# Reordering the first four tiles of a hybrid retention layer: earlier input norm, later keys, fewer filler matmuls

**Profile.** How to read it: one execution, slowest core, us unless ns; L and a number is a source line. 1 busy time by engine, 2 the same in 40 slices (tenths; PEclk the granted TensorE clock), 3 DMA queues, 4 the chain that set the end, 5 groups by cost and what they waited for, 6 DMA issues and landing times.

```text
span 3081.9 us, 48597 instructions; the slowest of 8 cores (3069.4 to 3081.9 us)
## 1 busy us (share of the span) xinstructions
PE 3042.6 (99%) x15023; PEld 1413.7 (46%) x15023; DVE 1350.0 (44%) x2963; ACT 1166.0 (38%) x1908; POOL 1148.1 (37%) x1110
## 2 busy tenths in 40 slices
PE   9999999999999999999999999999999999999998
PEld 4444444444444444444444444444444444444443
DVE  5862235426255261543616345163551625536132
ACT  6664644434244241432423334332342324423242
POOL 3542224415144261542505335152441514425042
PEclk9999999999999999999999999999999999999999
DMA  9997897868768586885868769677686877857564
GB/s 287 234 270 243 275 255 208 256 182 235 209 192 237 173 236 202 215 234 175 238 192 231 211 179 248 176 232 208 191 232 183 235 204 194 244 165 216 173 188 157
DMA packets 457177, 663.70 MB, mean 215 GB/s; under 512 B 326112, under 2 KB 334560, under 8 KB 437472
## 3 DMA queue, kind: packets, MB, share of 16 engines
q1 hardware_dynamic: 448480, 656.40, 73.6%
q0 software_dynamic: 8448, 4.20, 1.5%
HBM read 526.80 MB, written 60.82 MB: 191 GB/s over the span
## 4 chain that ended last, share of the span: by engine, by line
PE 91%; DMA 4%; SPq 2%; DVE 1%; issue 1%; ACT 1%; POOL 0%; DVEq 0%; POOLq 0%; ACTq 0%
PE psF L818 28%; PE psF L803 27%; PE psM L722 25%; PE psM L751 7%; PE psM L834 2%; DMA ringM<-mw 1%; SPq L1412 1%; PE psF L722 1%; DMA ktok<-qk 1%; DMA xst<-w_ple 1%; SPq L1448 1%; PE psF L751 0%; PE psM L773 0%; PE psM L790 0%; DMA xb<-x 0%
## 5 line engine op out<-in xcount | busy, mean ns | idle before, releaser
L803 PE MATMUL psF<-A,ringF 128*128 128x512 bf16 x4096 | 922.2, 379 | 1.1 <-ACT ringF L943 1.1
L818 PE MATMUL psF<-ringF,hT 128*128 128x512 bf16 x4096 | 891.4, 379 | 1.9 <-ACT ringF L940 1.9
L722 PE MATMUL psM<-ringM,A 128*128 128x512 bf16 x3776 | 868.9, 380 | 8.8 <-DMA ringM<-mw 3.7
L818 PEld LDWEIGHTS psF<-ringF,hT 128*128 128x128 bf16 x4096 | 400.7, 98 | 485.6 <-issue 2.8
L803 PEld LDWEIGHTS psF<-A,ringF 128*128 128x128 bf16 x4096 | 397.4, 98 | 467.4 <-issue 2.0
L722 PEld LDWEIGHTS psM<-ringM,A 128*128 128x128 bf16 x3776 | 366.2, 98 | 442.0 <-issue 17.3
L1264 POOL TENSOR_TENSOR nst<-nst,mhalf 128x1 f32<-128x1 f32 x256 | 152.7, 598 | 1013.9 <-DVE nst L1057 966.5
L926 ACT ACTIVATE xsb<-xb 128x1024 bf16<-128x1024 f32 x198 | 207.8, 1050 | 814.3 <-DVE xb L1188 774.4
L993 ACT ACTIVATE fsc<-psF 128x512 f32<-128x512 f32 x512 | 301.1, 592 | 550.3 <-PE psF L803 524.1
L1239 POOL TENSOR_TENSOR hT<-fsc 128x512 bf16<-128x512 f32 x256 | 267.6, 1045 | 386.8 <-ACT fsc L993 386.2
L1188 DVE TENSOR_TENSOR xb<-xb,psF 128x512 f32<-128x512 f32 x144 | 98.5, 687 | 670.4 <-PE psF L818 668.8
(11 more groups left out here) (141 smaller groups left out, 2195.6 us busy)
## 6 DMA issues: line engine op xcount, KB each, us to landing
ringF<-fw SPq DMA_DIRECT2D x460, 512.0 KB, 4.3
ringM<-mw SPq DMA_DIRECT2D x142, 1024.0 KB, 6.4
xb<-x SPq DMA_DIRECT2D x64, 512.0 KB, 6.1
out<-xb SPq DMA_DIRECT2D x62, 512.0 KB, 6.7
xst<-x SPq DMA_DIRECT2D x56, 512.0 KB, 6.2
fw<-ringF SPq DMA_DIRECT2D x32, 512.0 KB, 6.4
hT<-w_mix SPq DMA_DIRECT2D x16, 512.0 KB, 8.0
rot<-ROT SPq DMA_DIRECT2D x15, 512.0 KB, 6.0
```

The source lines that it names most:

```text
L722: m = e.matmul(ps, A[:, a, k, b * 128:(b + 1) * 128], w[:, k, :], start=k == 0, stop=k == 7)
L803: m = e.matmul(ps, w[:, k, i % 2 * 128:(i % 2 + 1) * 128], A[:, aslot("Tw", t), k, :], start=k == 0, stop=k == 7)
L818: m = e.matmul(ps, self.hT[:, f0 + k, b * 128:(b + 1) * 128], w[:, k, :], start=begins and k == 0, stop=ends and k == 3)
```

**Timings so far.**

| what | value |
|---|---|
| time, median of 3 runs | 3084.16 us (3081.99 to 3086.16) |
| the profiled execution's own time | 3083.68 us |
| its span, slowest core | 3081.9 us (cores 3069.4 to 3081.9) |
| TensorE busy | 3042.6 us, 99% |
| VectorE, ScalarE, GpSimd busy | 44%, 38%, 37% |
| chain of waits, share by TensorE | 91% |
| chain of waits, share by DMA | 4% |

**Reference program.**

```python
h = rmsnorm(x, g_mix)
q, k, v, g, u, sv = split(h @ w_in)                    # 6 x 512 columns
q, k = rotary(q), rotary(k) * 128 ** -0.5
r = layernorm_nogain(chunk_retention(q, k, v)) * ret_norm_g
y_ret = silu(g) * r
y_sg = spatial_gating(gelu(u), gelu(sv), w_s, b_s, sg_norm_g)
x = x + concatenate([y_ret, y_sg]) @ w_out
x = x + square(relu(rmsnorm(x, g_ffn) @ w_ff1)) @ w_ff2
x = x + sigmoid(rmsnorm(x, g_ple) @ w_ple_gate) * (p @ w_ple)
out = rmsnorm(x, g_final)
```

**Change tried.** In the orders of the first four tiles, steps change places; in the table of fillers, entries go. The steps of tile 2's input norm (`msqa`, `nvaa`, `npwa`, `nsca`, with the loads `xs` and transposes `Ta`) move ahead in the queues; two of tile 2's rotary steps (`rope:2.0-1`) come ahead of the last two `wo` steps of tile 1. Within the queues, VectorE's centring of the retention output (`rn`) and the casts and loads of weights trade places with their neighbours. In tile 3 the transpose of the keys and their decay (`Tk:3.0`, `kd:3.0-3`) move back, the decay behind all output additions of tile 2 (`wa:2.6-7`). The fillers ahead of `wo:1.2`, `wo:1.3`, `rope:3.0` and `v:3.0` go (14, 6, 9 and 5 matmuls), and those ahead of `tra:0.4` fall from 11 to 9.

```diff
-        "u:1.3@2 g:1.3@6 bs:1.3@9,2 wo:1.1 wo:1.5 wo:1.2 wo:1.6 wo:1.3 wo:1.7 rope:2.0-7 f:0.0@3 v:2.0-3 f:0.1@2 "
+        "u:1.3@2 g:1.3@6 bs:1.3@9,2 wo:1.1 wo:1.5 wo:1.2 wo:1.6 rope:2.0-1 wo:1.3 wo:1.7 rope:2.2-7 f:0.0@3 "
...
-        "ug:1.0 gh:0.3 cM:0.31 msqa:2.1 sbf:1.0 gh:1.0 ug:1.1 nsca:2.1 sbf:1.1 msqw:0.0 gh:1.1 sbf:1.2 msqw:0.1@3 "
-        "nscw:0.0 msqw:0.2@3 msqa:2.2@6 ug:1.2 gh:1.2 nscw:0.1-2 msqw:0.3 sbf:1.3 nsca:2.2 ug:1.3 gh:1.3 msqw:1.0 "
-        "nscw:0.3 msqw:1.1@3 nscw:1.0-1 msqa:2.3@5 nsca:2.3 msqw:1.2 nscw:1.2 cF:0.0-1 msqw:1.3 cF:0.3-4 nscw:1.3 "
+        "ug:1.0 gh:0.3 cM:0.31 msqa:2.1 nsca:2.1 sbf:1.0 gh:1.0 ug:1.1 sbf:1.1 msqw:0.0 gh:1.1 msqa:2.2 sbf:1.2 "
+        "msqw:0.1 nsca:2.2 nscw:0.0 msqw:0.2 ug:1.2 gh:1.2 nscw:0.1-2 msqw:0.3 sbf:1.3 msqa:2.3@2 ug:1.3 nsca:2.3 "
+        "gh:1.3 msqw:1.0 nscw:0.3 msqw:1.1@6 nscw:1.0-1 msqw:1.2 nscw:1.2 cF:0.0 msqw:1.3@3 cF:0.1 cF:0.3 "
...
-        "msqg:1.0 nscg:1.0 msqg:1.1-2@3 msqg:1.3@6 nscg:1.1-3 msqw:2.0 nscw:2.0 msqw:2.1-3 nscw:2.1-3 vc:3.0-3 "
+        "msqg:1.0 nscg:1.0 msqg:1.1-2@3 msqg:1.3@6 nscg:1.1-3 msqw:2.0 nscw:2.0 msqw:2.1-3 nscw:2.1 vc:3.0 "
+        "nscw:2.2 vc:3.1 nscw:2.3 vc:3.2-3 svg:3.0-3 sbf:3.0 re:2.0 sbf:3.1 re:2.1-2 sbf:3.2 re:2.3@2 re:2.4@1 "
...
-        "kd:1.0-3 rst:1.0 tg:1.0 gst:0.3 dec:1.1-2 wa:0.1 stu:1.0 rn:0.3 nvaa:2.1 rn:1.0 stu:1.1 wa:0.4 gst:1.0 "
-        "wa:0.2 rst:1.1 stu:1.2 tg:1.1 nvaw:0.0 gst:1.1 wa:0.5-6 rn:1.1 rst:1.2 wa:0.3 nvaw:0.1-2 tg:1.2 nvaa:2.2 "
-        "wa:0.7 dec:1.3 stu:1.3 gst:1.2 rn:1.2 wa:1.0 rst:1.3 nvaw:0.3 wa:1.4 tg:1.3 gst:1.3 wa:1.1 rn:1.3 "
-        "nvaw:1.0 wa:1.5 nvaw:1.1 wa:1.2 nvaa:2.3 wa:1.6 nvaw:1.2 wa:1.3 wa:1.7 ra:2.0-1 nvaw:1.3 ra:2.2-7 sq:0.0 "
+        "kd:1.0-3 rst:1.0 tg:1.0 gst:0.3 dec:1.1-2 wa:0.1 nvaa:2.1 stu:1.0 rn:0.3 rn:1.0 stu:1.1 wa:0.4 gst:1.0 "
+        "wa:0.2 rst:1.1 stu:1.2 tg:1.1 nvaw:0.0 nvaa:2.2 gst:1.1 wa:0.5-6 rn:1.1 rst:1.2 wa:0.3 nvaw:0.1-2 rn:1.2 "
+        "tg:1.2 gst:1.2 wa:0.7 dec:1.3 stu:1.3 wa:1.0 rst:1.3 nvaa:2.3 nvaw:0.3 wa:1.4 tg:1.3 rn:1.3 gst:1.3 "
+        "wa:1.1 nvaw:1.0 wa:1.5 nvaw:1.1 wa:1.2 wa:1.6 nvaw:1.2 ra:2.0-1 wa:1.3 wa:1.7 ra:2.2 nvaw:1.3 ra:2.3-7 "
...
-        "ha:1.9-10 ra:3.7 ha:1.11 nvag:1.1-2 wa:2.0 nvag:1.3 wa:2.1-5 nvaw:2.0 kd:3.0-3 wa:2.6-7 dec:3.0 "
-        "nvaw:2.1-3 svs:3.0-1 svt:3.0 svs:3.2 stu:3.0 svt:3.1 stu:3.1 dec:3.1 svs:3.3 svt:3.2 stu:3.2 rst:3.0 "
+        "ra:3.1-6 ha:1.9-10 ra:3.7 ha:1.11 nvag:1.1-2 wa:2.0 nvag:1.3 wa:2.1-5 nvaw:2.0 wa:2.6-7 dec:3.0 "
+        "nvaw:2.1-3 kd:3.0-3 svs:3.0-1 svt:3.0 svs:3.2 stu:3.0 svt:3.1 stu:3.1 dec:3.1 svs:3.3 svt:3.2 stu:3.2 "
...
-        "GM:0.25@H WM:0.3 GM:0.26 GM:0.27@H GM:0.28 Ty:0.0 GM:0.29@H GM:0.30 Tk:1.0 Ty:0.1 GM:0.31@H xs:2.1 "
-        "WM:0.6 Ty:0.2 WM:0.7 GF:0.0-2 Ty:0.3 Ta:2.1 xs:2.2 Ty:1.0 Tw:0.0 Ty:1.1 Tw:0.1-2 UM:2.0 Ta:2.2 Ty:1.2 "
-        "xs:2.3 UM:2.1 Tw:0.3 Ty:1.3 Tw:1.0-1 Ta:2.3 GF:0.35@X Tw:1.2 GF:0.3 GF:0.4@2 WF:0.0 GF:0.5@4 UM:2.2 "
+        "GM:0.25@H WM:0.3 GM:0.26 GM:0.27@H GM:0.28 Ty:0.0 GM:0.29@H GM:0.30 Tk:1.0 GM:0.31@H Ty:0.1 xs:2.1 "
+        "WM:0.6 Ty:0.2 WM:0.7 Ta:2.1 Ty:0.3 xs:2.2 GF:0.0-2 Ty:1.0 Ta:2.2 xs:2.3 Ty:1.1 Tw:0.0-2 Ty:1.2 UM:2.0 "
+        "Ta:2.3 Tw:0.3 Ty:1.3 UM:2.1 Tw:1.0-1 GF:0.35@X Tw:1.2 GF:0.3 GF:0.4@2 WF:0.0 GF:0.5@4 UM:2.2 WF:0.1 "
...
-        "Tg:1.0 UM:2.6 UF:2.0 UM:2.7 UF:2.1 UM:3.2 rot:4.0 Tk:3.0 Tg:1.1-3 UM:3.5 Tw:2.0-3 UF:2.2-3 UM:1.8 UF:2.4 "
-        "UM:1.9 UF:2.5-9 UM:3.4 UF:2.10-11 O:1.0 X:3.0 O:1.1 Tp:2.0 UM:3.3 UF:2.12 X:3.1 Ta:4.0 xs:4.1 O:1.2-3 "
+        "UF:1.23 Ta:3.2 xs:3.3 UM:3.0 O:0.0 Tp:1.0 O:0.1 Ta:3.3 UM:3.1 xs:4.0 O:0.2-3 X:2.0-3 UM:2.6 Tg:1.0 "
+        "UF:2.0 UM:2.7 UF:2.1 UM:3.2 rot:4.0 Tg:1.1-3 Tw:2.0 UM:3.5 Tk:3.0 Tw:2.1-3 UF:2.2-3 UM:1.8 UF:2.4 UM:1.9 "
...
-IDLE = {("tra", 0, 0): (30, None), ("v", 0, 0): (18, None), ("tra", 0, 4): (11, None), ("rope", 0, 0): (6, None),
+IDLE = {("tra", 0, 0): (30, None), ("v", 0, 0): (18, None), ("tra", 0, 4): (9, None), ("rope", 0, 0): (6, None),
         ("sc", 0, 1): (3, ("sc", 1, 0)), ("bs", 0, 1): (2, ("sc", 1, 0)), ("u", 0, 2): (6, ("sc", 1, 0)),
         ("su", 0, 1): (3, ("sc", 1, 0)), ("o", 0, 1): (4, ("sc", 1, 0)), ("sc", 0, 3): (4, ("sc", 1, 0)),
-        ("sc", 1, 1): (6, None), ("wo", 1, 2): (14, None), ("wo", 1, 3): (6, None),
-        ("rope", 3, 0): (9, None), ("v", 3, 0): (5, None)}
+        ("sc", 1, 1): (6, None)}
```

**Predicted.** TensorE, busy 99% of the span where the change acts, was taken to set the time. About 3 us at tile 1, some 4 at tile 3 and 0.4 at the start sum to 7.4, less about 1: 3077.6 us, range 3071.5 to 3084.

**Effect.** Run time stayed within half a per cent, down by 0.17%.

The change took 3082.41 us (median), the kernel before, run beside it, 3086.39 us. The ratio is 0.9983, 95% interval 0.9975 to 0.9991: faster by 0.17%, about 5.2 us, where 6.6 us were forecast. The profiled execution took 3078.38 us.

A forecast was written before the change was run, and what follows sets the result against it.

The forecast's parts named there:

- nothing is won at the first of the two waits in tile 1's output projection: Tile 1's output projection, 1.72 us wait: fillers go, but the transposed block still lands when its DMA does; no gain.
- two rotary steps fill the second wait, about 3 us: End of tile 1's output projection: 16 rotary matmuls, about 3.45 us, fill 3.26 us of fillers and wait; wins about 3 us.
- nine fillers ahead of tile 3's rotary steps are won, 1.94 us: Tile 3, ahead of the rotary steps: nine fillers have no wait behind them, so their 1.94 us should be won.
- tile 3's value products lose their 3.56 us wait, and a wait for a weight unit takes about 1 us back: Tile 3: output additions put first remove most of the 3.56 us wait; a weight-unit wait may return about 1 us.
- two fillers less at the start give about 0.4 us: Start of the kernel: two fillers fewer give about 0.4 us, if anything.
- later waits for weight casts take back about 1 us: Later in the kernel: waits for weight casts take back about 1 us of the summed 7.4 us.
- The way it might have ended slower: Norm steps ahead in in-order queues delay tile 1's last two transposes; idle TensorE drops its clock: about 3092 us, chance 0.10.

**Why the prediction came out right in size and wrong in its parts.**

The kernel became 0.17% faster (3082.41 us against 3086.39; interval of the ratio 0.9975 to 0.9991), where 3077.6 us against 3084.16, a gain of 6.6 us, was predicted. The measured gain is about 5.2 us and the time lies inside the range given. That the sum came out near is luck: two large errors in it nearly cancel. (Its own terms, 7.4 us less 1, give 6.4 us and not 6.6.)

**The main cause.** The reordering puts TensorE 9.4 us ahead by the first MLP step at 172.6 us (median of the cores), and 6.6 of these are given back within 60 us, because the load of the weight unit (1 MB) for tile 2's value products did not move with the rest. It was issued 2.7 to 3.0 us after its place had come free, behind two other loads and a store, where it had been 0.6 us, and landed 9.4 to 10.8 us after its issue, where it had been 6.8 to 7.9. TensorE waits for it 4.1 us in the median core, and in the wait or at its end it falls from full to half clock, on all eight cores, for 3.4 to 6.8 us; the granted clock of 172 to 190 us is 0.81 on core 0, and was 1.00. With that load alone issued ahead of two other loads and a store, the value products started 4.4 us sooner, no core fell to half clock there, and the kernel took 3074.91 us, ratio 0.9974 to the kernel before (0.9963 to 0.9985) instead of 0.9983; the intervals overlap, so the cause is shown by the traces and not by the times. On clocks, the Trainium skill (TensorE: Matmul & The Clock Gate, section "What's actually happening") says that the throttled state is the default and that activity releases it. The traces fit that: twelve filler matmuls put into the later wait at tile 3 left all eight cores at full clock there, where six had fallen without them.

**Step "nothing is won at the first of the two waits in tile 1's output projection": wrong, by 5.1 us.** The prediction took the landing of tile 1's third output block as given. In the kernel before, its transpose stood in the DMA queue behind a weight load of 1 MB that waited for TensorE, and behind another transpose. The change puts it ahead of that load. From the second output block's products to the third's the median core then needed 3.29 us instead of 8.38, fillers included, with no wait at all. With the transpose put back behind the load, and nothing else, 3.5 us of wait came back. There it was still issued 1.1 us ahead of the second block's products, but landed only 6.6 to 8.2 us later, just behind the load, instead of 3.1 to 5.1 us: its late landing behind the load cost more than its late issue.

**Step "two rotary steps fill the second wait, about 3 us": right.** They run in the gap, and the wait that was left behind them is 0.24 us on core 4. From the third output block's products to the first MLP step the median core needs 20.72 us instead of 24.07, 3.35 us less.

**Step "nine fillers ahead of tile 3's rotary steps are won, 1.94 us": right.** From the MLP step `h:1.64` ahead of them to the rotary steps the median core needs 11.22 us instead of 13.17, 1.95 us less.

**Step "tile 3's value products lose their 3.56 us wait, and a wait for a weight unit takes about 1 us back": the mechanism was right and the return mis-sized.** The wait did go: the second value product started 8.2 us ahead. But the unit for the next projection was issued only behind four transposes that held the queue, and TensorE waited 4.56 us for it on core 4, the core that the prediction read, and 2.6 to 3.8 us on the others. It had been late before, too (issued 5.1 to 7.7 us after its place had come free, and 3.1 to 5.3 us in the change), but the wait for the additions had hidden most of that. Six of eight cores then ran at half clock, where four had before. With tile 3's part the way from ahead of it to the eleventh MLP step of tile 2 took 85.24 us, with that part put back 86.40, and 87.14 in the kernel before: 1.2 to 1.9 us won instead of about 4, no more than the nine fillers had held. With twelve fillers in the new wait, which kept the clock, it took 82.63 us, 4.5 us less than before. This rests on one profiled execution of each kernel. The times do not settle it: with tile 3's part put back the ratio was 0.9996 (0.9986 to 1.0006; 3081.48 us), about 4 us above the change's 0.9983, and the intervals overlap.

**Step "two fillers less at the start give about 0.4 us": right at first, but not kept as such.** The median core is 0.4 us ahead behind them and 0.6 us behind at the first output product of tile 0; at tile 1's second output block it is 1.4 us ahead, by moves between them that the prediction gave no price.

**Step "later waits for weight casts take back about 1 us": wrong in kind.** The waits for casts between 357 and 410 us hardly changed: 0.43, 0.63 and 1.92 us before, 0.43, 0.44 and 1.76 after on core 4. What took time back were the waits for two weight units of the mixer, and the clock.

**The way it might have ended slower** was that tile 1's last transposes would be held up and the idle engine's clock drop. The transposes came sooner; the drop came, but at other waits.

Not settled: why the weight unit for tile 2's value products took 10.0 to 12.2 us to land in the run with fillers at both waits, and 9.4 to 10.8 in the change; what tile 3's part is worth in time; and how the leads in the traces add up to the measured time. By the mean over the cores the change is 4.5 us ahead behind tile 3 and 3.3 us at the last MLP step, the slowest cores of the two profiled executions lie 5.1 us apart (3081.9 and 3076.8 us), and the ratio says 5.2 us.

**What to carry to other kernels.**

A gain on the critical engine is kept only if the load that it next needs moves ahead with it: when an engine runs ahead, follow each buffer from the step that frees it to the load that fills it, and ask what stands ahead of that load in its queue. Filler matmuls do two jobs, since they cost time and hold the clock; where they are taken out and a wait stays, the half-clock stretch behind it belongs in the sum. In a queue of transfers, look at what stands just ahead of a small one that an engine waits for: a step that waits itself holds it up, and a large load right ahead of it can delay its landing even when it is issued in time. And medians over cores do not add up; a stretch is better measured within each core.

**What the runs showed of the hardware.**

- Waits of 2.8 to 4.6 us without matmuls were followed by 3.4 or 6.8 us at half clock on all eight cores at the first place; a wait of 1.72 us right behind 14 filler matmuls was not. Behind 16 fillers put there, waits of 2.7 and 3.1 us were, and waits of 0.5 to 2.0 us on the six other cores were not. At tile 3, after the change, waits of 2.6 and 2.9 us on two cores were not followed by it either, and waits of 3.0 to 4.6 us on the other six were.
- A load of 1 MB took from 6.8 to 12.2 us from issue to landing at the same point of the program: 7.0 to 8.9 us issued ahead of two other loads and a store, 9.4 to 10.8 us right behind them (all cores), and in the run with fillers, in the same order, 10.0 to 12.2. The Trainium skill (Trainium Kernel Development and Optimization, section "Key Constraints") states of DMAs issued from the queues of SyncE, ScalarE and GpSimd that all run on the same 16 engines and interleave. These times fit it; the DMA share from 172 to 190 us is 1.07 to 1.17 on all cores (1.01 to 1.11 before).
- A transpose of one block landed 3.1 to 5.1 us after its issue with no large load right ahead of it, and 6.6 to 8.2 us right behind a load of 1 MB, 1.4 to 1.7 us after that load landed (six cores).
